# The first stage of an eight-core hybrid encoder, its two woven streams rewritten as one program per engine

## The edit

`constants` and its barrier are gone, and its loads go into stage A. `s5_prepare` and `input_stream` become one function, `stage_a`, in which each engine's instructions are written out in one fixed order. The parameters and then the first half blocks of x are the first loads asked for. On VectorE the norms of the four blocks stand between the pieces of the S5 work, block 0 ahead of the powers of A and block 3 ahead of everything that reads the transposed weights. The tables cw, sw and m8, and several memsets, are made by GpSimd. dt is made in one group of 16 tiles, after unit 7 of u. The S5 matrices are turned and made (turn_z, make_t) between units of u. Each Tm block is written by four instructions of 128x128 that add the diagonal themselves, in place of one add of 128x512 with a product made ahead. The load of the next weights (ring[0]) is asked for after unit 15, before the last rows are made.

```diff
-    constants(C)
     layer0_mixer(C)
...
-    weave(C, [s5_prepare(C, T), input_stream(C, T, hnT, ring, ring_in)], [0] * 14 + [1] * 6 + evenly(30, 31) + [0] * 10 + [1] * 5)
+    stage_a(C, T, hnT, ring, ring_in)
...
     def sp():
+        nc.sync.dma_start(out=par[:], in_=I["p_s5_par"]).then_inc(*par_in.inc())
+        load_x(0)
+        gcol(0, mix_g[0], g0_in)
+        nc.sync.dma_start(out=bb[:], in_=I["p_s5_b"]).then_inc(*b_in.inc())
+        load_x(1)
+        nc.sync.dma_start(out=cc[:], in_=I["p_s5_c"]).then_inc(*c_in.inc())
+        nc.sync.dma_start(out=C.identf[:], in_=I["c_ident"]).then_inc(*ident_in.inc())
...
+        load_x(2)
+        load_x(3)
+        gcol(1, mix_g[1], g_in)
...
     def dve():
+        def norm(b):
+            v.wait_ge(*rooted.at(b))
+            for k in range(KT):
+                ins = v.scalar_tensor_tensor(hnT[:, k, b * 512:(b + 1) * 512], x_half(b, k // 4)[:, k % 4, :],
+                                             C.gcols[:, 0, k:k + 1], rs[:], ALU.mult, ALU.mult)
...
+        def put_t(n):
+            v.wait_ge(*t_mm.at(n))
+            for a in range(4):
+                pr = n * 4 + a
+                ins = v.scalar_tensor_tensor(T["Tm"][:, pr], eqm[:], dcol[:, pr:pr + 1], ptt[:, a], ALU.mult, ALU.add)
+            ins.then_inc(*t_put.inc())
...
+        do(v.tensor_copy(P[:, :, :, 0], A1[:]))
+        v.wait_ge(*ident_in.at(0))
+        v.tensor_copy(C.identb[:], C.identf[:]).then_inc(*ident_made.inc())
+        v.wait_ge(*g0_in.at(0))
+        norm(0)
+        for n in (1, 2, 4):
+            a = (P[:, 0, :, 0:n], P[:, 1, :, 0:n])
...
+        norm(1)
...
+        weights_b(0, 2)
+        norm(2)
+        weights_b(1, 0)
...
+        mark["cb"] = dstep.now()
+        norm(3)
...
+        put_z(0)
+        put_t(0)
...
+        v.tensor_tensor(dtda[:, :, 0:16], dtp, dtb[:, :].unsqueeze(1).to_broadcast([128, NT, 16]), ALU.add).then_inc(*dt_added.inc())
+        put_z(1)
+        put_t(1)
...
+        put_z(2)
+        put_t(2)
+        weights_c(0)
+        rows(0)
+        put_z(3)
+        put_t(3)
+        rows(1)
+        weights_c(1)
+        rows(2)
...
+        rows(3)
 
     def pool():
+        g.memset(C.RH[:], 0.0).then_inc(*rh_set.inc())
+        g.wait_ge(*sined.at(0))
+        times(both(E2), both(E1), both(E1), gt1[:], gt2[:])
+        times(both(E4), both(E2), both(E2), gt1[:], gt2[:])
+        times((cw[:, :, 1], sw[:, :, 1]), both(E4), both(E4), gt1[:], gt2[:])
+        for n in (1, 2, 4, 8, 16, 32):
+            a = (cw[:, :, 1:1 + n], sw[:, :, 1:1 + n])
+            b = tuple(tb[:, :, n:n + 1].to_broadcast([128, 16, n]) for tb in (cw, sw))
+            times((cw[:, :, 1 + n:1 + 2 * n], sw[:, :, 1 + n:1 + 2 * n]), a, b, d1[:, :, 0:n], d2[:, :, 0:n])
...
+        g.wait_ge(*normed.at(6))
+        g.dma_start(out=ring[1], in_=wslice(Win, 1536, 512)).then_inc(*ring_in[1].inc())
+        g.wait_ge(*normed.at(7))
+        g.dma_start(out=ring[2], in_=wslice(Win, 512, 512)).then_inc(*ring_in[2].inc())
+        g.dma_start(out=T["gw"][:], in_=I["p_glu_w"]).then_inc(*gw_in.inc())
+        g.wait_ge(*mm.at(15))
+        g.dma_start(out=ring[0], in_=wslice(Win, 2048, 512)).then_inc(*ring_in[0].inc())
...
     def pe():
+        sums(0)
+        sums(1)
+        for n in range(4):
+            unit(n)
+        sums(2)
+        unit(4)
+        unit(5)
+        sums(3)
+        unit(6)
+        turn_z(0)
+        make_t(0)
+        unit(7)
+        t_.wait_ge(*wdt_in.at(0))
+        t_.wait_ge(*normed.at(7))
+        for t in range(NT):
+            for k in range(KT):
+                ins = t_.matmul(dtp[:, t, :], hnT[:, k, t * 128:(t + 1) * 128], wdt[:, k, :], start=(k == 0), stop=(k == KT - 1))
+        ins.then_inc(*dt_mm.inc())
+        turn_z(1)
+        make_t(1)
+        unit(8)
...
+        turn_z(2)
+        make_t(2)
+        unit(9)
+        unit(10)
+        rows(0)
+        unit(11)
+        turn_z(3)
+        make_t(3)
+        unit(12)
+        rows(1)
+        unit(13)
+        unit(14)
+        rows(2)
+        unit(15)
+        rows(3)
```

More of the change, by code:

```diff
@@ L190, in build @@
     return nc
[L193 to L217, removed]
 def serial(e, ev, ins):
@@ L300, in input_stream @@
     Win = I["ev_in_w"][0]
+    par = C.sbuf("par", [128, 3, 16], F32)
+    bb = C.sbuf("bin", [128, 2, 16, 16], F32)
+    cc = C.sbuf("cin", [128, 2, 16, 16], F32)
+    ccb = C.sbuf("cinb", [128, 2, 16, 16], BF16)
+    dcol = C.sbuf("dcol", [128, 16], F32)
+    eqm = C.sbuf("eqm", [128, 8, 16], F32)
+    lrs, mag = C.sbuf("lrs", [128, 16], F32), C.sbuf("mag", [128, 16], F32)
+    th2, tf, rr, E1 = (C.sbuf(n, [128, 2, 16], F32) for n in ("th2", "tf", "rr", "E1"))
+    ti = C.sbuf("ti", [128, 2, 16], I32)
+    E2, E4, A1 = (C.sbuf(n, [128, 2, 16], F32) for n in ("E2", "E4", "A1"))
+    den, am1, t1, t2, kre, kim = (C.sbuf(n, [128, 16], F32) for n in ("den", "am1", "t1", "t2", "kre", "kim"))
+    gt1, gt2, m2 = (C.sbuf(n, [128, 16], F32) for n in ("gt1", "gt2", "m2"))
+    Bb = C.sbuf("Bb", [128, 2, 16, 16], F32)
+    P = C.sbuf("Pow", [128, 2, 16, 8], F32)
+    PR = C.sbuf("PowR", [128, 2, 16, 8], F32)
+    q1, q2 = C.sbuf("q1", [128, 16, 8, 16], F32), C.sbuf("q2", [128, 16, 8, 16], F32)
+    c1, c2 = C.sbuf("c1", [128, 16, 16], F32), C.sbuf("c2", [128, 16, 16], F32)
+    d1, d2 = C.sbuf("cs1", [128, 16, 32], F32), C.sbuf("cs2", [128, 16, 32], F32)
+    WR = C.sbuf("WR", [128, 16, 2, 11, 16], BF16)
     xb = C.sbufs("xb", 2, [128, 4, 512], F32)
@@ L317, in input_stream @@
     pp = D2[0:112, :].rearrange("p (j t) -> p j t", j=4)
+    par_in, b_in, c_in, d_in, gb_in = (C.event(n, dma=True) for n in ("s5_par_in", "s5_b_in", "s5_c_in", "s5_d_in", "glu_b_in"))
+    gw_in = C.event("glu_w_in", sw=True)
     x_in, x1_in = C.slots("x_in", 2), C.slots("x1_in", 2)
+    g0_in, g_in, ident_in = C.event("gcol0_in", dma=True), C.event("gcols_in", dma=True), C.event("ident_in", dma=True)
     wdt_in, dtb_in, alog_in = C.event("wdt_in", sw=True), C.event("dtb_in", dma=True), C.event("alog_in", dma=True)
@@ L329, in x_half @@
+    mark = {}
     def x_half(b, h):
-        return xb1[h] if b == 1 else xb[h][:]
+        return xb1[h] if b % 2 else xb[h][:]
     def x_landed(e, b, h):
[L333 to L359, removed]
+        e.wait_ge(*(x1_in if b % 2 else x_in)[h].at(b // 2))
@@ L363, in load_x @@
             if b >= 2:
-                nc.sync.wait_ge(*normed.at(2 * (0 if b == 2 else 2) + h))
-            e = x1_in[h] if b == 1 else x_in[h]
+                nc.sync.wait_ge(*normed.at(2 * (b - 2) + h))
             nc.sync.dma_start(out=x_half(b, h),
                               in_=I["p_xT"].rearrange("(k p) t -> p k t", p=128)[:, 4 * h:4 * h + 4, b * 512:(b + 1) * 512]
-                              ).then_inc(*e.inc())
+                              ).then_inc(*(x1_in if b % 2 else x_in)[h].inc())
@@ L370, in sp, with gcol @@
+    def gcol(dst, src, e):
+        nc.sync.dma_start(out=C.gcols[:, dst, :], in_=src, allow_slow_non_contiguous=True).then_inc(*e.inc())
     def sp():
[L371 to L389, removed]
@@ L390, in sp @@
-        nc.sync.wait_ge(*part_stored.now())
-        yield
-    def pool():
+        mix_g, ffn_g = (I[n].rearrange("l (k p) -> l p k", p=128) for n in ("norm_mix_g", "norm_ffn_g"))
+        nc.sync.dma_start(out=par[:], in_=I["p_s5_par"]).then_inc(*par_in.inc())
[5 more added lines that the diff above has]
+        nc.sync.dma_start(out=C.identf[:], in_=I["c_ident"]).then_inc(*ident_in.inc())
@@ new lines, in sp @@
+        nc.sync.dma_start(out=negA[:], in_=I["ssd_a_log"][0].partition_broadcast(128)).then_inc(*alog_in.inc())
+        nc.sync.dma_start(out=dtb[:], in_=I["ssd_dt_bias"][0].partition_broadcast(128)).then_inc(*dtb_in.inc())
+        nc.sync.dma_start(out=C.onehot[:], in_=I["c_onehot"]).then_inc(*const_in.inc())
+        nc.sync.dma_start(out=C.trif[:], in_=I["c_tri"]).then_inc(*const_in.inc())
+        nc.sync.dma_start(out=part[:], in_=I["c_part"]).then_inc(*const_in.inc())
+        nc.sync.dma_start(out=dcol[:], in_=I["p_s5_d"]).then_inc(*d_in.inc())
@@ new lines, in sp @@
+        nc.sync.dma_start(out=eqm[:], in_=I["c_eqm"]).then_inc(*d_in.inc())
+        nc.sync.dma_start(out=T["gb"][:], in_=I["p_glu_b"]).then_inc(*gb_in.inc())
+        load_x(2)
+        load_x(3)
+        gcol(1, mix_g[1], g_in)
+        gcol(2, ffn_g[0], g_in)
+        gcol(3, ffn_g[1], g_in)
+        gcol(4, I["final_norm_g"].rearrange("(k p) -> p k", p=128), g_in)
+        nc.sync.dma_start(out=C.d_LT[64:112, :].rearrange("p (a t) -> p a t", t=128),
+                          in_=C.onesb[0:48, :].unsqueeze(1).to_broadcast([48, 16, 128])).then_inc(*part_stored.inc())
@@ new lines, in pool, with do, times, both @@
+    def pool():
+        def do(ins):
+            serial(g, gstep, ins)
+        def times(o, a, b, x, y):
+            do(g.tensor_tensor(x, a[0], b[0], ALU.mult))
+            do(g.tensor_tensor(y, a[1], b[1], ALU.mult))
```

(172 more changed lines are left out.)

494 lines of the change are left out of this document (146 added, 348 removed).

## The computation

```python
hn = rmsnorm(x, norm_mix_g[0])                     # (2048, 1024) a core
proj = hn @ ev_in_w[0]
u, z, xbc, dt_raw = split_cols(proj, (512, 1024, 1536, 16))
# s5_mixer
step = exp(log_step)[:, None]
mag = exp(lr * step)
a_re, a_im = mag * cos(li * step), mag * sin(li * step)
den = lr * lr + li * li
k_re = ((a_re - 1.0) * lr + a_im * li) / den
k_im = (a_im * lr - (a_re - 1.0) * li) / den
bb_re = k_re[..., None] * br - k_im[..., None] * bi
bb_im = k_re[..., None] * bi + k_im[..., None] * br
...
# ssd_mixer
dt = softplus(dt_raw + dt_bias)
da = dt * -exp(a_log)
a_cum = cumsum(da, axis=-1)                        # in chunks of 64
```

## The kernel as it stood

| what | value |
|---|---|
| median of 3 runs | 2376.49 us (2366.35 to 2579.85) |
| the profiled execution, its own time | 2369.27 us |
| its span, slowest core | 2367.8 us (cores 2329.5 to 2367.8) |
| mean granted TensorE clock of that core | 0.924 of full speed |
| PE busy over the span | 84% |
| VectorE (DVE) busy over the span | 49% |

### Profiler output for the unedited kernel

The page is one execution under the profiler, slowest core; times in us unless marked ns, Lnnn a source line. Parts: engine busy times, 40 slices in busy tenths (PEclk is TensorE's granted clock), DMA queues, the critical chain, the costliest instruction groups (busy, mean ns, idle before and its releaser), DMA issues.

```text
span 2367.8 us, 35252 instructions; the slowest of 8 cores (2329.5 to 2367.8 us)
## 1 busy us (share of the span) xinstructions
PE 1989.8 (84%) x11239; PEld 938.9 (40%) x11432; DVE 1160.1 (49%) x1751; ACT 821.0 (35%) x1233; POOL 672.2 (28%) x955
## 2 busy tenths in 40 slices
PE   2558678648999999999869999798997997999997
PEld 0334444213444444444324444344443453444333
DVE  6648787675635647422155333243453453353332
ACT  2216566423633624411041344243331231231411
POOL 0001010245444534423103300122452453353221
PEclk9669999757999999999979999899998999999999
DMA  5411222328999899899652642556897898898796
GB/s 141 82 27 37 50 57 64 96 77 177 152 173 149 150 169 163 134 140 152 113 114 70 145 118 76 134 140 147 149 176 143 156 171 163 149 175 139 116 212 144
DMA packets 239954, 304.12 MB, mean 128 GB/s; under 512 B 79952, under 2 KB 143504, under 8 KB 238112
## 3 DMA queue, kind: packets, MB, share of 16 engines
q0 software_dynamic: 97136, 188.33, 50.6%
q1 hardware_dynamic: 142640, 113.53, 16.2%
HBM read 438.02 MB, written 52.04 MB: 207 GB/s over the span
## 4 chain that ended last, share of the span: by engine, by line
PE 61%; DVE 6%; DMA 5%; issue 4%; ACT 3%; SPq 2%; POOL 1%; DVEq 0%; ACTq 0%; POOLq 0%; PEldq 0%
PE f_ps L1405 12%; PE l_ps L1405 10%; PE l_ps L1907 8%; PE l_ps L1360 6%; PE f_ps L1360 6%; PE l_ps L1382 5%; PE f_ps L1382 4%; DMA a_V<-d_V 2%; PE l_x L2048 2%; PE l_x L2087 1%; PE l_x L2093 1%; DMA l_region<-p_gu 1%; SPq L2385 1%; PE l_x L2074 1%; DVE x_yb L1719 1%
## 5 line engine op out<-in xcount | busy, mean ns | idle before, releaser
L1405 PE MATMUL l_ps<-l_region 128*128 128x512 bf16 x1374 | 325.9, 387 | 15.3 <-DVE l_region L1484 7.7
L1405 PE MATMUL f_ps<-f_hn,f_w 128*128 128x512 bf16 x1374 | 316.6, 382 | 11.0 <-DVE f_aT L1461 5.1
L1907 PE MATMUL l_ps<-l_region 128*128 128x512 bf16 x995 | 236.9, 387 | 8.9 <-SPq L162 4.1
L1405 PEld LDWEIGHTS l_ps<-l_region 128*128 128x128 bf16 x1408 | 136.7, 99 | 179.6 <-issue 38.4
L1405 PEld LDWEIGHTS f_ps<-f_hn,f_w 128*128 128x128 bf16 x1408 | 134.8, 98 | 176.9 <-issue 23.3
L1360 PE MATMUL l_ps<-l_region 128*128 128x512 bf16 x686 | 155.4, 379 | 1.4 <-DMA l_region<-p_dn 0.4
L1332 POOL DMA_DIRECT2D l_region<-p_gu x176 | 95.1, 541 | 215.1 <-PE l_ps L1405 156.2
L1360 PE MATMUL f_ps<-f_aT,f_w 128*128 128x512 bf16 x689 | 154.3, 379 | 1.0 <-issue 0.3
L1332 POOL DMA_DIRECT2D f_w<-p_gu x176 | 94.9, 541 | 195.2 <-PE f_ps L1405 153.4
L1907 PEld LDWEIGHTS l_ps<-l_region 128*128 128x128 bf16 x1024 | 99.9, 100 | 121.0 <-issue 18.5
L1918 ACT ACTIVATE l_region<-l_ps 128x512 bf16<-128x512 f32 x128 | 76.0, 597 | 199.5 <-PE l_ps L1907 192.7
(11 more groups left out here) (374 smaller groups left out, 3321.2 us busy)
## 6 DMA issues: line engine op xcount, KB each, us to landing
f_w<-p_gu POOLq DMA_DIRECT2D x176, 256.0 KB, 5.8
l_region<-p_gu POOLq DMA_DIRECT2D x176, 256.0 KB, 8.2
f_w<-p_dn POOLq DMA_DIRECT2D x64, 352.0 KB, 9.0
l_region<-p_dn POOLq DMA_DIRECT2D x64, 352.0 KB, 8.2
l_region<-p_out POOLq DMA_DIRECT2D x64, 256.0 KB, 5.2
f_w<-p_out POOLq DMA_DIRECT2D x64, 192.0 KB, 4.9
l_region<-p_vg POOLq DMA_DIRECT2D x9, 1024.0 KB, 10.0
hT<-p_xT SPq DMA_DIRECT2D x4, 2048.0 KB, 17.3
```

Of the source, the lines that this page charges most:

```text
L1405: ins = t_.matmul(ps[i % 3][:], w[:, k, :], hn[:, k, :], start=(k == 0), stop=(k == KT - 1))
L1907: ins = nc.tensor.matmul(C.P3[n % 3][:], hnT[:, k, t * 128:(t + 1) * 128], w_ring[i % 3][:, k, :], start=(k == 0), stop=(k == KT - 1))
```

## On the chip

The edit saved 1.3% of the run time.

The changed kernel takes 2335.03 us (median; 2331.34 to 2337.73). The kernel before takes 2371.42 us in the median of its four executions. Some executions are disturbed (the cores of one die show a lower granted clock, and the time is some per cent longer) and comparisons leave them out: without the one of them here (2579.85 us) the kernel before has a median of 2366.35 us, of one experiment too few executions remained for a ratio, and of the profile of another only cores 0 to 3 are read. The ratio is 0.9866, 95% interval [0.9838, 0.9894]: faster by 1.3%, which is some 32 us (25 to 38 us). The profiled execution's slowest core spans 2336.2 us, where that of before spans 2367.8 us.

The account below looks back on a forecast made before the run. A chain of short pieces, mostly on VectorE, with TensorE behind at a reduced clock, was taken to bound stage A. From 2371 us, 40 us saved less 3 us given back left about 2334 us, range 2316 to 2353 us.

Parts of the forecast that it names:

- The barrier of the constants: Start of stage A: nothing useful is done in the first 9 us, so removing this barrier saves about 8 us.
- Block 3 normed near 72 us: Stage A: x landing about 11 us sooner and the barrier's 8 us bring block 3's norm 31 us forward from 102.6 us.
- Some 51 us from block 3's norm to unit 15's end: Stage A: about 50 us of TensorE work, mostly at low clock, ends unit 15 near 123 us, not 162.9 us.
- The barrier still waiting about 10 us for the next weights: End of stage A: weights still asked for after unit 15, so stage B starts near 133 us instead of 173 us.
- 40 us less 3 us given back: Stage A: 40 us saved, less 3 us for waits between engines and GpSimd's work beside VectorE.
- The way to the other side: Stage A: GpSimd's 58 table steps slow VectorE, norms and weight loads slip by 45 us, and the kernel takes 2379 us.

## Looking back

### Why the prediction was right, and where it was not

The forecast was 2334 us, from 2316 to 2353 us, within 2%. Measured were 2335.03 us. The total and its direction are right; three of its terms are not, and their errors partly cancelled.

**The main cause.** The kernel is faster because its first stage ends 28.5 us sooner (stage B's first matmul at 142.1 us instead of 170.6 us, mean of the cores), and three parts of the change, each undone alone, carry most of it. With the first barrier put back stage B starts 6.9 us later. With the tables of cosine and sine put back on VectorE it starts 8.6 us later. With block 3 of x loaded behind block 2's norm again, instead of behind block 1's, it starts 8.3 us later. These three and dt in two groups undone together give 21.2 us back, and the kernel then takes 0.9988 [0.9953, 1.0024] of the time before. The last 7.4 us are in what was not undone, and the traces show what they are: the barrier no longer waits for the next weights. Both kernels ask for these weights when unit 15 has ended, and they land some 10 us later (9.7 us on the slowest core before, 10.8 us after). Before, the last rows were ready at the same time as unit 15: in the mean their stores had been issued by 160.9 us, and stage B had to wait 9.7 us more. With the four parts undone the stores are issued by 161.7 us, 0.8 us later, but that is long after unit 15, the weights have landed by then, and stage B starts 1.6 us after the stores: 8.2 us of waiting less, and work that ends 0.8 us later. No run changed the weights' request alone.

**The barrier of the constants, put at about 8 us.** Right: with that barrier put back stage B starts 6.9 us later. This is net of a new wait for the identity, which now lands behind x.

**Block 3 normed near 72 us instead of 102.6 us.** This step failed; it was 84.7 us. Block 0 of x did land some 11 us sooner, as forecast (its halves are squared from 14.4 and 19.3 us on, instead of 26.3 and 29.5 us). But VectorE idled 15.2 us ahead of its first norm and not 11 us, 2.5 us of it since the identity (28.4 us) came later than the norm's factors (25.9 us). And GpSimd's table steps stretched block 0's norm from 5.39 to 10.03 us and five products of the powers from 0.19 us to between 1.02 and 1.75 us. With GpSimd's cosine and sine steps left out altogether block 3 was normed 7.3 us sooner and stage B started 7.4 us sooner, so this term is worth 7.4 us, and the prediction had given it and all waits between engines 3 us.

**Some 51 us from block 3's norm to unit 15's end.** This step failed in the other direction: it took 42.9 us (84.7 to 127.6 us), 8 us less. The estimate counted about 50 us of TensorE work, mostly at the lower level of the clock (0.50); in that stretch TensorE was busy for 37.9 us, at a granted clock of 0.75 in the mean. Before, the same mark to mark took 60 us on the slowest core with 39.8 us of TensorE work at 0.65, so most of what this stretch lost is TensorE's idle time (20.5 us before, 5.0 us after).

**The barrier still waiting about 10 us for the next weights, and stage B starting near 133 us.** This step failed too. The weights were asked for at 128.2 us and landed 10.8 us later, at 139.0 us, and the barrier did not wait for them. It waited for the last rows: TensorE had sat 7.42 us until the third rows were ready, which stood on VectorE behind three instructions of 2.29 us each, and the stores of the last rows ended the stage at 142.9 us on the slowest core, 15.3 us after unit 15.

**Where the total was lucky.** The three errors are 12.7 us too early for block 3's norm, 8 us too long from there to unit 15 and 5 us too short behind it, so stage B started at 142.9 us and not near 133 us. The stage saved 28.5 us in the mean (30.2 us between the slowest cores), where 40 us less 3 us given back were forecast. The time came out within about 1 us all the same because the forecast set out from 2371 us, while the kernel before takes 2366.35 us: a base some 5 us too high and a saving some 6 us too large cancelled.

**The way to the other side.** GpSimd's steps were to slow the norms by 45 us. The mechanism is real, but its size is 7.4 us. On VectorE the same steps, with the few of m8, cost 16.0 us. Against that place, the tables on GpSimd delay block 3's norm by 7.7 us (84.7 against 77.1 us in the mean), which the stretch up to unit 15's end takes back (42.0 against 49.5 us), and they shorten what stands behind unit 15 by 8.9 us (15.3 against 24.2 us).

**What the change did for nothing.** The norms ahead of the S5 work brought nothing: behind the powers and both weight products, with the identity's wait moved along, stage B starts 2.4 us sooner still (138.9 us against 141.3 us, cores 0 to 3). VectorE then waits 16.6 us between the norms (5.73 + 4.16 + 6.73 us on core 3) instead of 15.2 us in front of them. It is the wait that has to move: with the norms moved alone and the identity's wait left where it was, stage B starts 18.1 us later. dt in one group brought nothing: in two groups stage B starts at 142.0 us.

### What to carry to other kernels

Where a stage is a chain of short pieces over several engines, undo the parts of a rewrite one by one and read the first instruction of the next stage on all cores; the busy shares and the total time are too coarse for 7 us in 2340 us. The load that had ended the stage here cost nothing more once the stage's own last work stood behind its request for longer (15.3 us) than it took to land (10.8 us). A load that a block's chain waits for is worth asking for one block sooner (8.3 us here), while the order of pieces on one engine may be worth nothing if a wait merely moves. Work moved to GpSimd is not free beside VectorE: the tables cost 7.4 us on GpSimd here, against 16.0 us on VectorE. Where VectorE waits anyway, or its pieces are off the chain, it should cost less still; that is argued and was not run.

### What the runs showed of the hardware

VectorE and GpSimd held each other up for whole instructions, in both directions. GpSimd's products of 128x512 made VectorE's products of 16 columns take 1.06 to 1.11 us instead of 0.19 us; VectorE's products of 128x2048 (2.29 us) made GpSimd's products of 16 columns take 2.25 us instead of 0.22 to 0.25 us and themselves stayed at 2.29 us. The Trainium skill, SBUF — State Buffer, section Who interferes with whom, says that a VectorE instruction with two inputs in SBUF contends with a GpSimd instruction that reads SBUF, and that the order of issue decides which of the two is blocked. This case's traces agree with both parts: GpSimd's step began at 38.22 us and VectorE's product of 38.55 us took 1.06 us; VectorE's product began at 66.05 us and GpSimd's step of 66.17 us took 2.25 us.

SyncE's requests are not free either. In the changed kernel the request for the B matrix (256 KB), behind 2 MB of x and the first layer's gains, held the queue for 11.48 us, from 3.08 us on, so block 1 of x, next in order, was asked for at 14.60 us, no sooner than in the kernel before (13.68 us):

```profile
1.53 0.96 SPq L333 DMA_DIRECT2D xb<-p_xT  x2
2.53 0.51 SPq L338 DMA_DIRECT2D gcols<-norm_mix_g  x1
3.08 11.48 SPq L345 DMA_DIRECT2D bin<-p_s_b  x1
14.60 0.46 SPq L333 DMA_DIRECT2D hT<-p_xT  x1
```

With the gains loaded ahead of a barrier the hold-up was there as well (8.65 us on the second half of block 1), so it does not take the gains' small pieces between the requests to make it. What sets its length was not tried.
